# Query units multiplied in full fp32 from six raw slots, a weighted sum placed inside each level of the inversion, and decays and scalings moved to ScalarE

**Profile.** One profiled execution on the slowest core, in us unless ns is written; L12 is line 12 of the kernel. 1 busy time (PEld: TensorE's weight loads), 2 busy tenths in 40 slices (PEclk: granted clock), 3 DMA queues, 4 the chain that ended last, 5 costly groups with the idle time before them and its releaser, 6 DMA issues. The chain is left out here.

```text
span 1203.0 us, 22138 instructions; the slowest of 8 cores (1189.8 to 1203.0 us)
## 1 busy us (share of the span) xinstructions
PE 1038.0 (86%) x9870; PEld 557.2 (46%) x9870; DVE 577.5 (48%) x901; ACT 298.9 (25%) x583; POOL 140.2 (12%) x60
## 2 busy tenths in 40 slices
PE   4467688999899898989887688996999999999985
PEld 1233345776667676767665475423222222222211
DVE  6756762787878787878785353012111111111002
ACT  3311113424343333333322233002211111111102
POOL 0411102211121221213022300000000000000000
PEclk9789988999999999999998689897999999999998
DMA  9899975255556464646374498795899999999996
GB/s 289 314 309 339 342 278 191 63 192 205 177 185 211 150 212 159 211 176 234 134 265 164 176 312 313 240 345 223 309 330 343 344 331 347 344 338 343 342 335 223
DMA packets 47512, 310.91 MB, mean 258 GB/s; under 512 B 5300, under 2 KB 5300, under 8 KB 15160
## 3 DMA queue, kind: packets, MB, share of 16 engines
q1 hardware_dynamic: 46552, 306.86, 74.2%
q10 hardware_dynamic: 864, 2.62, 0.6%
HBM read 308.41 MB, written 1.05 MB: 257 GB/s over the span
## 5 line engine op out<-in xcount | busy, mean ns | idle before, releaser
L745 DVE CUSTOM_DVE_ANT_0 work<-work,vec 128x2048 f32<-128x2048 f32 x96 | 242.4, 2532 | 47.6 <-DMA work<-in_w_mod 47.6
L1999 DVE SCALAR_TENSOR_TENSOR ff_conved<-ff_ut,vec,ff_conved 128x64 f32<-128x64 f32 x88 | 24.7, 281 | 311.3 <-ACT ff_conved L1927 310.8
L556 POOL TENSOR_TENSOR w_lo<-w_raw,w_hi 128x1024 fp32r<-128x1024 f32 x40 | 114.8, 2872 | 428.1 <-ACT w_hi L576 428.1
L1081 PE MATMUL bank<-h_hi,w_hi 128*128 128x512 f32 x256 | 111.7, 436 | 1.8 <-DVE z L738 1.8
L1081 PE MATMUL bank<-h_hi,w_lo 128*128 128x512 f32 x256 | 111.0, 434 | 0.0
L1081 PE MATMUL bank<-h_lo,w_hi 128*128 128x512 f32 x256 | 104.9, 410 | 0.0
L1056 PE MATMUL bank<-piece,work 128*128 128x320 f32 x128 | 50.5, 551 | 48.8 <-DVE work L751 48.6
L1848 PE MATMUL bank<-stream_h,ff_h 128*64 128x512 f32 x328 | 80.9, 615 | 2.0 <-DMA stream_h<-in_w_up 2.0
L1911 ACT ACTIVATE ff_u<-bank 128x512 f32<-128x512 f32 x11 | 6.6, 597 | 253.1 <-PE bank L1852 253.1
L1848 PE MATMUL bank<-work,ff_h 128*64 128x512 f32 x264 | 65.4, 617 | 4.5 <-ACT ff_h L1903 2.9
L1056 PEld LDWEIGHTS bank<-piece,work 128*128 128x128 f32 x128 | 29.7, 242 | 73.4 <-DVE work L751 44.1
(11 more groups left out here) (315 smaller groups left out, 1560.3 us busy)
## 6 DMA issues: line engine op xcount, KB each, us to landing
work<-in_w_mod SPq DMA_DIRECT2D x96, 1024.0 KB, 7.1
stream_h<-in_w_up SPq DMA_DIRECT2D x41, 1024.0 KB, 24.3
work<-in_w_up SPq DMA_DIRECT2D x33, 1024.0 KB, 20.9
work<-in_w_down SPq DMA_DIRECT2D x22, 1024.0 KB, 32.0
w_raw<-in_w_in SPq DMA_DIRECT2D x40, 512.0 KB, 5.9
stream_h<-in_w_down SPq DMA_DIRECT2D x15, 1024.0 KB, 26.2
piece<-in_pieces SPq DMA_DIRECT2D x16, 896.0 KB, 11.2
stream_ring<-in_w_up SPq DMA_DIRECT2D x14, 1024.0 KB, 23.3
```

Source lines behind the costliest of these rows:

```text
L556: pool.tensor_tensor(m["w_lo"][:, u % 2, :], m["w_raw"][:, u % 2, :], m["w_hi"][:, u % 2, :].bitcast(F32), ALU.subtract).then_inc(s["lo_re ...
L745: dve.tensor_tensor_reduce(buf[:, u % MSLOTS, :], buf[:, u % MSLOTS, :], silu[:], 1.0, vec(m, "b_mod", c), ALU.mult, ALU.add, accum_out=m[ ...
L1081: mm = pe.matmul((b_k if j < 2 else b_v)[:], w[:, u % 2, i * P:(i + 1) * P], h[:, k_, :], start=k_ == 0 and n % 3 == 0, stop=k_ == KD - 1 ...
L1999: dve.scalar_tensor_tensor(out=conved[:, v, j % 4, :], in0=ut[:, v, j % 4, HALO - 1:N - 1], scalar=conv(n, 4 * v + 1), in1=conved[:, v, j ...
```

**Timings so far.**

| what | value |
|---|---|
| time before, median of 3 runs | 1206.12 us (1205.59 to 1206.84) |
| the profiled execution's own time | 1204.74 us |
| its span on core 4, the slowest | 1203.0 us (cores 1189.8 to 1203.0) |
| busy: TensorE, VectorE, ScalarE, GpSimd | 1038.0, 577.5, 298.9, 140.2 us |
| read from HBM | 308.41 MB a core |
| stages of the span | start 0 to 190; first stage of products to 226; pairs 0 to 7 to 692; attention to 759; output projection and MLP to 1203 |

**Computes.**

```python
h = rms_norm(x, g_pre_mix) * (1 + scale_m) + shift_m      # mod = silu(c) @ w_mod + b_mod, six parts
p = h @ w_in                                              # r, k, v, small latents | q_lat, kv_lat, k_rope
p_rwkv = p_rwkv + (shift_prev(p_rwkv) - p_rwkv) * mu_shift
decay = exp(-exp(w_log));  a = sigmoid(a0 + ad @ w_iclr_up)
kk = normalised(k * k_k);  k = k * (1 + (a - 1) * k_a)
state = state * w_t - (state @ kk_t) kk_t * a_t + v_t k_t # RWKV-7 recurrence over time, 16 heads of 64
y_t = state @ r_t
y_mla = attention(q_lat, kv_lat, k_rope)                  # 8 heads, block-causal
x = x + gate_m * rms_norm(concat(y_rwkv, y_mla) @ w_out, g_post_mix)
x = x + gate_f * rms_norm(conv_ffn(rms_norm(x) ...))      # D_FF 5632, gated, causal conv of width 3
```

**Patch.**

- **Query units raw.** The eight query units are not rounded any more. They land in six raw slots that take the whole ring (two are the raw slots, four the hi/lo slots of the last key/value units as these come free), and TensorE multiplies them in full fp32 by `h_own` = h_hi + h_lo of the core's own 128 positions, which GpSimd adds up once (128x2048). 16 fp32 matmuls of 512 columns take the place of 48 fp32r products; LAST_SHARE is 1, 1, 0, 1, 2, 1, 0.
- **Start.** mask(n-1) and low_part(n-2) move between the two sums of iteration n. The hi and lo slots of a unit lie side by side, so that unit 0 may be rounded after first_part(14), and not after first_part(15). keys(0) comes before lat2 and lat3, and six products come before the two transposes of the gate latent.
- **Levels.** In a pair VectorE's order is now step(l), sum_mod, grown(l) for levels 0 to 3, and the work of pair q stands behind grown or between the steps. SHARE is 8, 9, 4, 3, 4, 2, 2 (was 10, 8, 3, 4, 5, 3, 1).
- **ScalarE.** The exclusive decays are the exponential of L shifted by one column (with a column of ones set once), so L802 is gone. t2 becomes an affine on ScalarE, (k_a/2) a + (1 - k_a/2), so L812 is gone and k is one product. For pairs 2 to 7 the multiplication by (1 - mu) of keys and values is done by ScalarE (`scaled_keys`, `scaled_values`), VectorE adds the shifted part.

```diff
-        m["piece"], _ = mem.put("piece", [P, BSLOTS, PIECE], F32, mem.ring)
+        w_parts, _ = mem.put("w_parts", [P, 2, 2, UNIT], F32R, at)
+        m["w_hi"], m["w_lo"] = w_parts[:, :, 0, :], w_parts[:, :, 1, :]
+        m["q_raw"], _ = mem.put("q_raw", [P, 6, UNIT], F32, mem.ring)
+        m["piece"] = [mem.put(f"piece{n}", [P, PIECE], F32, mem.ring + off)[0]
+                      for n, off in enumerate((0, PIECE * 4, 4 * UNIT * 4))]
...
-SHARE = {"start": 10, "first": 8, "second": 3, "solve": 4, "solved": 5, "chain": 3, "end": 1}
+SHARE = {"start": 8, "first": 9, "second": 4, "solve": 3, "solved": 4, "chain": 2, "end": 2}
-LAST_SHARE = {"start": 4, "first": 4, "second": 1, "solve": 2, "solved": 3, "chain": 2, "end": 0}
+LAST_SHARE = {"start": 1, "first": 1, "second": 0, "solve": 1, "solved": 2, "chain": 1, "end": 0}
...
+            def load_q(j):
+                if j < 2:
+                    sp.wait_ge(s["lo_ready"], stage_unit(KV_STAGES, 2 + j) + 1)
+                elif j < 6:
+                    sp.wait_ge(s["unit_used"], stage_unit(KV_STAGES, 1 + j // 2) + 1)
+                else:
+                    sp.wait_ge(s["unit_used"], stage_unit(LAST_STAGE, j - 6) + 1)
+                sp.dma_start(m["q_raw"][:, j % 6, :], d["w_in"][stage_unit(LAST_STAGE, j)])
...
+                queries = {6: {4: (0,), 5: (1,)}, 7: {0: (2, 3), 1: (4, 5)}}.get(p, {})
...
+            pool.wait_ge(s["bc"], NPAIR)
+            pool.tensor_tensor(h_own, m["h_hi"][:, :, OWN].bitcast(F32), m["h_lo"][:, :, OWN].bitcast(F32),
+                               ALU.add).then_inc(s["h_own"], 1)
...
-                    act.wait_ge(s["block_used"], KD)
+                    act.wait_ge(s["block_used"], KD - 1 + u)
...
+            def scaled_keys(f):
+                act.wait_ge(s["unit_used"], stage_unit(f, 1) + 1)
+                act.wait_ge(s["kc"], f)
+                act.activation(k, b_k[:], ACT.Copy, scale=omm(8 + f)).then_inc(s["scaled_kv"], 1)
+            def scaled_values(f):
+                act.wait_ge(s["unit_used"], stage_unit(f, 3) + 1)
+                act.wait_ge(s["tr"], 5 * (f - 2) + 1)
+                act.wait_ge(s["bonus"], f - 1)
+                act.activation(v[f % 2], b_v[:], ACT.Copy, scale=omm(16 + f)).then_inc(s["scaled_kv"], 1)
...
+                act.wait_ge(s["a_in"], q + 1)
+                act.activation(t2, a, ACT.Identity, scale=half_bias("k_a", q), bias=m["rest_ka"][:, q:q + 1])
...
-                act.activation(t1, t1, ACT.Exp, scale=-DECAY_C).then_inc(s["e_ex"], 1)
+                act.activation(chunks(t1)[:, :, 1:CH], chunks(L)[:, :, 0:CH - 1], ACT.Exp, scale=-DECAY_C)
...
-                dve.tensor_tensor(t1, L, sw, ALU.subtract).then_inc(s["scan_x"], 1)
...
-                dve.tensor_scalar(t2, a, -1.0, half_bias("k_a", q), ALU.add, ALU.mult).then_inc(s["t2"], 1)
-                dve.scalar_tensor_tensor(out=k, in0=t2, scalar=1.0, in1=k, op0=ALU.add, op1=ALU.mult)
+                dve.tensor_tensor(k, t2, k, ALU.mult).then_inc(s["k2"], 1)
...
             for n in range(KD):
-                for u in (2 * n, 2 * n + 1):
-                    sum_mod(u)
+                sum_mod(2 * n)
+                if n >= 1:
+                    mask(n - 1)
+                if n >= 2:
+                    low_part(n - 2)
+                sum_mod(2 * n + 1)
...
                 step(0)
-                grown(0)
                 if ahead:
                     own_r(q)
                     norm(q)
                 sum_mod(next(mods))
+                grown(0)
                 step(1)
                 if ahead:
                     inverse_norm(q)
+                sum_mod(next(mods))
                 grown(1)
                 if ahead:
                     decay_sums(q)
+                step(2)
                 sum_mod(next(mods))
-                step(2)
+                grown(2)
                 if ahead:
                     normed_keys(q)
-                grown(2)
+                step(3)
+                sum_mod(next(mods))
+                grown(3)
                 if ahead:
                     kept_keys(q)
-                sum_mod(next(mods))
-                step(3)
+                step(4)
                 if ahead:
                     own_rk(q)
-                grown(3)
-                if ahead:
                     learned(q)
-                sum_mod(next(mods))
-                step(4)
-                if ahead:
                     a_tile(q)
                     own_bonus(q)
                 sum_mod(next(mods))
...
+                if f == LAST_STAGE:
+                    mm = pe.matmul(b_v[:], h_own[:, x, :], m["q_raw"][:, j % 6, n * T:(n + 1) * T], start=x == 0,
+                                   stop=x == KD - 1)
...
+            pe.wait_ge(s["h_lo"], KD)
+            for x in range(6):
+                product(1, x)
             pe.wait_ge(s["own"], 4)
```

More of the change, by code:

```diff
@@ L339, in stage_mix @@
             s[f"piece_loaded{j}"] = nc.alloc_semaphore(f"mx_piece_loaded{j}")
+        for j in range(6):
+            s[f"q_loaded{j}"] = nc.alloc_semaphore(f"mx_q_loaded{j}")
         for j in range(2):
@@ L527, in _ @@
                 mods = list(range(2 * KD + p * PAIR_MODS + MSLOTS, min(2 * KD + (p + 1) * PAIR_MODS + MSLOTS, MODS)))
[L528 to L532, removed]
+                units = [stage_unit(p + 3, j) for j in range(4)] if p + 3 < LAST_STAGE else []
+                queries = {6: {4: (0,), 5: (1,)}, 7: {0: (2, 3), 1: (4, 5)}}.get(p, {})
                 for n, u in enumerate(mods):
@@ L536, in _ @@
                         load_low(p + 2)
-                    for _ in range(after.count(n)):
+                    if units and n in (2, 4, 5):
                         load_unit(units.pop(0))
+                    for j in queries.get(n, ()):
+                        load_q(j)
                 for u in units:
                     load_unit(u)
+            for j in (6, 7):
+                load_q(j)
             sp.wait_ge(s["mod_summed"], MODS)
@@ L646, in _ @@
             round_unit(stage_unit(1, 0))
+            act.wait_ge(s["block_used"], KD)
             for n in range(4):
@@ L706, in pair @@
                 act.activation(TU[:, 0:4, :], four(bank[3][:]), ACT.Copy).then_inc(s["tu_a"], 1)
-                if not ahead:
-                    round_unit(stage_unit(LAST_STAGE, 6))
+                if p + 2 < KV_STAGES:
+                    scaled_keys(p + 2)
                 act.wait_ge(s["hs_made"], p + 1)
@@ L1073, in product @@
                     pe.wait_ge(s["lat_kept"], 2)
+                    pe.wait_ge(s["h_own"], 1)
                 w, h = split(n % 3)
-                if per == 6:
-                    k_, i = 2 * j + n // 3, n // 3
-                    mm = pe.matmul(b_v[:], h[:, k_, OWN], w[:, u % 2, i * T:(i + 1) * T], start=k_ == 0 and n % 3 == 0,
-                                   stop=k_ == KD - 1 and n % 3 == 2)
+                if f == LAST_STAGE:
+                    mm = pe.matmul(b_v[:], h_own[:, x, :], m["q_raw"][:, j % 6, n * T:(n + 1) * T], start=x == 0,
+                                   stop=x == KD - 1)
                 else:
@@ L1137, in _ @@
             mm.then_inc(s["gd_turned"], 1)
-            pe.wait_ge(s["h_lo"], KD)
-            for x in range(24):
+            for x in range(6, 24):
                 product(1, x)
```

81 lines of the change are left out of this document (46 added, 35 removed).

**After the run.** The edit saved 4.8% of the run time.

The changed kernel takes 1146.29 us (median of 4 runs, 1144.78 to 1151.02) where the kernel before, on the same chip, takes 1205.86 (1203.04 to 1206.84): a ratio of 0.9516, 95% interval 0.9483 to 0.9550, 58 us less. The forecast was 48 less, 1158. Repeated on another chip the ratio was 0.9516 again (0.9491 to 0.9541). A time given for a kernel is the median of all its executions, but where some of them fell into the chip's slower state the ratio leaves those out, so effects are taken from ratios. From here on an effect in us is a difference of two such ratios times 1206. Most ratios are uncertain by 0.2 to 0.4%, some 3 to 5 us, e4's by 0.55% and e11's by 0.7%.

The account below looks back on a forecast made before the run. TensorE's own list, with waits in it, sets the pace in the pairs; DMA is full from 1000 to 1119. Start 8, middle 26 and pair 7 14 make 48 us: 1204.74 - 48 = 1156.7, plus 1.4 to the median, 1158; range 1146 to 1178.

Parts of the forecast that it names:

- more than forecast: Case: the 1.0 us of slack is not needed and pair 7 keeps the full clock; 1148 us, chance 0.11.
- The terms of a pair: Pairs 0 to 6: 56.95 us today, less waits 3.8 and clock 0.7, plus ScalarE 0.2, GpSimd 0.3, turn 0.3.
- 1.0 for slack: Pairs 0 to 6: 1.0 us a pair added (0 to 2) for semaphores each level passes with little slack.
- rounding term: Start, after the last part: earlier rounding of unit 0 wins 3 us, a shorter pause's clock one more; 4 us (2 to 6).
- mask term: Start: the last mask, moved ahead of the last sum, comes earlier by the sum and its weight wait; 4 us (0 to 5).
- Middle, 26 us: Pairs 0 to 6: each falls from 56.95 to 53.2 us, winning 7 x 3.7 = 26 us (10 to 32).
- Pair 7, 14 us: Pair 7: waits 17.7 us gone, matmuls cost 2.8, grown waits 4.5, h_own 0.7, clock returns 4; 14 us won (8 to 20).
- The term that failed: Pair 7: a granted clock above 0.77 gives back about 4 us (0 to 8).
- The rival that half of the gain is lost there: Tail: fuller slots or less bandwidth for eight cores lose half of the time won ahead; 1182 us, chance 0.06.
- the one of the grown wait: Levels: the sum overruns and the wait for step becomes one for grown; middle wins 10, 1174 us, chance 0.13.
- the one of a late weight block ahead of grown: Between step(l) and grown(l): weights not landed when the sum is due, 35 levels held back; 1236 us, chance 0.04.
- The signs that were named: Profile after: step and norm waits gone, clock 1.00 in pairs 0 to 6, DMA full at 343 GB/s in last 100 us.

Follow-up runs that it names:

- e4: Changed kernel with ScalarE's three new tasks (exclusive subtraction, t2, scaled keys and values) back on VectorE: 1152.28 us, ratio 0.9525.
- e11: Changed kernel with each of the 16 query matmuls issued twice into the same sum: 1153.43 us, ratio 0.9613.
- e1: Changed kernel with the start as before (sums' order, first rounding, keys(0), six products): 1158.33 us, ratio 0.9598.
- e5: Changed kernel with only the start's order of mask and sum put back: 1160.21 us, ratio 0.9563.
- e6: Changed kernel with only the first rounding back behind first_part(15), with keys(0) and the products: 1158.64 us, ratio 0.9549.
- e8: The changed kernel unaltered, measured again on the chip of e5 and e6, where the kernel before takes 1212.77 us: ratio 0.9516.
- e3: Changed kernel with query units rounded and multiplied as 48 fp32r products again, no h_own, loads and LAST_SHARE as before: 1166.05 us, ratio 0.9622.
- e9: Kernel before with only VectorE's new order in the levels and the new SHARE: 1173.88 us, ratio 0.9734.
- e2: Changed kernel with VectorE's old order in the levels and the old SHARE, ScalarE's new work kept: 1174.80 us, ratio 0.9731.
- e7: Changed kernel with pair 7's four sums of levels 0 to 3 moved later and query units 2 to 5 requested ahead of modulation loads: 1164.34 us, ratio 0.9619.

**Why the prediction was right, and which terms were off.**

The time, 1146.3, is inside the range of 1146 to 1178 by 0.3 us only, 4 us below the forecast case (1150 to 1166) and next to the case "more than forecast", 1148, which had a chance of 0.11. That case named what happened: no loss for slack in the levels, and the full clock in pair 7. The places where time was won are those named, by the waits named. The sizes are another matter: the clock of pair 7 was sized much too small, the start a little, and the middle came out right by luck.

**A sum that was added up wrongly.** The terms of a pair, 56.95 - 3.8 - 0.7 + 0.2 + 0.3 + 0.3, make 53.25 and not 52.2. With the 1.0 for slack that is 54.25, 2.7 us won a pair, 19 in seven and not 26, and the whole forecast would have been 41 us and 1165. The 1.0 us for slack was not needed either, and the two errors cancel.

**Start, 8 us: a little undersized.** The first product came at 182.76 and not at about 186, 11.35 us earlier than the earlier trace rows have it; in the median of the cores it is 9.3 us (192.4 and 183.1), and undoing gives 9.9 (e1), as 5.7 for the mask and 4.0 for the rounding (e5, e6). The rounding term, 4, is right. The mask term was 4. In the traces shown the last sum also ends 3.1 us earlier (172.3, was 175.5), which the estimate left out. e5 against e8 takes it apart: of the 6.3 us that the order of masks gives to the first product, 1.9 come from sums that end earlier, so the old order had held back sums and loads as well, and the other 4.4 are what the term priced. The whole excess over 8 us is smaller than the interval of e1.

**Middle, 26 us: right in size, by the two errors above.** Undoing it gives 25.9 in time (16.4 in six pairs), adding it to the kernel before 32, and before to after the table has 3.9 us a pair or 27 for seven. The steps inside a level were worked out well. In pair 2:

```profile
334.69 0.69 PE L1086 MATMUL bank<-z,work 64*64 64x64 f32 x32
...
336.06 2.74 DVE L797 CUSTOM_DVE_ANT_0 work<-work,vec 128x2048 f32<-128x2048 f32 x1
...
338.75 0.69 DVE L975 TENSOR_TENSOR z<-z,bank 128x512 f32<-128x512 f32 x1
...
340.13 0.69 PE L1086 MATMUL bank<-z,work 64*64 64x64 f32 x32
```

Begin to begin is 5.44 us, where about 5.4 was worked out. This sum meets a remainder on GpSimd (334.26, 2.39 us) and takes 2.74, not 2.34; grown follows it at once, at 338.75. Finish stands at 337.99, and 0.76 us behind it is the earliest that grown can start: the sum fitted the gap exactly, and the cover of 0.7 behind it stayed untouched. The added 1.0 us a pair for tight semaphores was too much: a mean pair takes 52.9 us (317.2 for six), where the sum without it is 53.25. An undisturbed pair takes 52.1 us. What fills the mean are pair 6, 53.4 on all cores, and single pairs of 54 to 56 us, with gaps that the profile puts down to issue (2.5 us once) and a clock of 0.97 in pair 4. The wait for ScalarE's copy behind t2 is 0.45 us a pair (3.1 in 7), where 0.2 was taken.

**ScalarE's moves** were costed near nothing for the total, and e4 measures 1.1 us with the new order.

**Pair 7, 14 us: undersized.** It became 44.9 us, not 53: 21.8 less in the table, and 12.8 in time when undone. Of its terms, the waits of 17.7 us all went. Begin waits 4.1 us for grown, where 4.5 was taken. The fp32 matmul costs 0.86 us as worked out:

```profile
612.09 1.12 PE L1129 MATMUL bank<-q_raw,z 128*128 128x512 f32 x2
615.04 1.98 PE L1129 MATMUL bank<-q_raw,z 128*128 128x512 f32 x4
```

Two of them (four records) take 1.98 where one takes 1.12. The Trainium skill, FP8 and Floating Point Precision, "TensorE Precision Notes", has true fp32 as four passes; the trace agrees, with 0.86 us against 0.23 for an fp32r product. e11 shows why this price is not paid in full: 9.5 of the 13.8 us that 16 more matmuls cost appear in pair 7, the rest lies under the sums.

The term that failed is the clock. It was taken to give back 4 us (0 to 8), and pair 7 ran at 1.00 throughout. In the kernel before, pair 7 opens with 1.6 us of small matmuls (L1028, L1222, L1230) that the changed kernel has done ahead of its y. The window without them:

```profile
626.46:691.78 65.32, 44.03 (x698) 31.70 (x696) 30.89 (x39) 15.58 (x28) 20.26 (x7) 0.76 0.49 183
```

TensorE was busy 44.0 us there and, with 2.8 us more work, 37.1 after: the clock gave back 44.0 + 2.8 - 37.1 = 9.7 us. e3's window gives some 9 in the same way. On the two cores shown pair 7 went from 66.95 to 44.89 us. Its terms are 17.7 for the waits, less 2.8 and 4.1, with 9.7 for the clock and 1.6 for what moved ahead of y: 22.1. With stops of 5.7 and 7.0 us in the pair the clock was 0.77, and with none above 1.8 it was 1.00; the estimate had counted the waits in full and the clock at less than half.

Undoing gives 18 in the pair, but 12.8 in time. In part that is the middle: with the queries old, pairs 1 to 6 take about 2 us less, and all of it in pair 6, which takes 53.3 to 53.4 us in every run with the new order and the new query units (median of the cores), and 51.1 and 50.9 with the old units (e3, e9). What the query units add there is h_own, priced at 0.7 us (0 to 3), and it costs 2.3. It holds up one sum, as forecast, but for 4.4 us:

```profile
572.99 6.73 DVE L797 CUSTOM_DVE_ANT_0 work<-work,vec 128x2048 f32<-128x2048 f32 x1
573.02 4.56 POOL L592 TENSOR_TENSOR z<-h_hi,h_lo 128x2048 f32<-128x2048 f32 x1 [9.56 <-DVE z L895]
```

The rest of the difference, some 3 us, is within the interval of e3 and stays open.

**Sum of the parts.** 9.9, 25.9, 12.8 and 1.1 make 49.7 us of the 58. Each carries 3 to 5 us of uncertainty or more, but the six pairs of the table show where a part is missing: the levels give 26.6 us there alone (e9 against before) and 16.4 beside ScalarE's new work (e2 against after), and ScalarE's work gives 7.1 with the old order and some 1 to 3 with the new (1.2 by e4 against e1, 0.4 a pair by the waits). Both act on the same wait, so each undone alone costs less than it gives alone.

**The tail** follows nearly one to one: 510.2 before, 512.6 after, and 510 to 515 in every run, whether pair 7 ended at 627 (after) or 655 us (e9). What grew lies between pair 7 and the output projection, 66.4 us before and 68.4 after; from the first multiplication of the output projection on nothing did. The rival that half of the gain is lost there falls. So does the one of the grown wait (none in pairs 0 to 6), and the one of a late weight block ahead of grown; e7 shows the related danger, a load queued behind others that wait for sums, and its price.

**The signs that were named.** Most came true. Four did not in full: the mask of the turn holds begin(0) of pair 7 for 1.8 us on the core shown, where over 1.5 was to speak against the forecast, though in pairs 1 to 6 it never does, and before it was 0.9 us (2.2 on one core); grown holds begin for 1.0 us in pair 7, which the sum for that pair had foreseen and the list of signs had not; the clock is 0.97 in pair 4; and the DMA is at 341 GB/s only to 1060, as it fell in the last 83 us of the kernel before too.

**What to carry to other kernels.**

When the engine that sets the pace waits in each turn of a loop for another engine whose long operation could stand in a gap that it idles through anyway, move that operation: one reordering, with TensorE's fills moved to suit it, gave 32 us on the kernel before. The transfer of work to another engine took away the same wait: it is worth about 7 us in six pairs with the old order and some 1 to 3 with the new, so two cures of one wait are not added up. Before a consumer is delayed, follow what its slots release: e7 lost 12 us to two loads that stood in one queue behind requests for those slots. Judge a costlier instruction by what stands around it, as a matmul of 0.86 us in place of three of 0.23 cost less than the rounding chain that fed the three. Price a removed stop with the clock behind it: here 17.7 us of waits brought 9.7 us of clock.

**What had not been expected of the hardware.**

- GpSimd's 128x2048 addition (4.56 us) and VectorE's sum that starts with it (6.73 us, 2.34 alone) add up almost exactly, 2.34 + 4.56 = 6.90: VectorE gets next to nothing done meanwhile. A shorter overlap costs less, 0.4 us where the sum starts 1.8 us into a remainder of 2.39.
- TensorE's gaps named issue, of 1.3 to 2.9 us, are in the profiles of both kernels, at changing places. The cores of one profile of the changed kernel differ by up to 17 us in pairs 1 to 6 (314.0 to 330.9, e8). A single core's pair length is no measure of an edit worth 1%.
